# The strict mask of the stick-breaking heads: from a product on TensorE to an addition on VectorE

**Profiler page.** How to read it: one execution, slowest core, us unless ns; L and a number is a source line. 1 busy time by engine, 2 the same in 40 slices (tenths; PEclk the granted TensorE clock), 3 DMA queues, 4 the chain that set the end, 5 groups by cost and what they waited for, 6 DMA issues and landing times.

```text
span 1179.5 us, 21096 instructions
## 1 busy us (share of the span) xinstructions
PE 1166.5 (99%) x7590; PEld 1073.4 (91%) x7590; DVE 745.6 (63%) x1398; ACT 638.7 (54%) x1003; POOL 681.0 (58%) x593
## 2 busy tenths in 40 slices
PE   8999999999999999999999999999999999999997
PEld 7999999889999999988888889878999999998886
DVE  7888877658787878623251375644878777862325
ACT  6665556548665656533252365444866565653324
POOL 2435555327877777666744332612787777766672
PEclk9999999999999999999999999999999999999999
DMA  7222222112333223223233211311233332323211
GB/s 274 102 107 76 103 73 73 41 67 102 114 107 107 107 104 109 90 107 106 73 106 115 83 72 37 143 37 36 101 114 107 107 107 103 111 90 107 106 73 72
DMA packets 17336, 114.05 MB, mean 97 GB/s; under 512 B 1920, under 2 KB 2304, under 8 KB 4608
## 3 DMA queue, kind: packets, MB, share of 16 engines
q1 hardware_dynamic: 16416, 110.40, 26.1%
q10 hardware_dynamic: 864, 2.88, 0.7%
HBM read 111.18 MB, written 2.10 MB: 96 GB/s over the span
## 4 chain that ended last, share of the span: by engine, by line
PE 93%; DVE 3%; ACT 2%; issue 2%; DMA 0%; DVEq 0%; SPq 0%; ACTq 0%
PE ps L2113 34%; PE ps L2161 17%; PE ps L1914 8%; PE ps L1771 7%; PE ps L1805 3%; PE ps L1833 3%; PE ps L2294 2%; PE ps L2274 2%; PE ps L1878 2%; PE ps L1822 2%; PE ps L1955 2%; PE ps L2198 1%; PE ps L1883 1%; PE ps L1941 1%; PE ps L1713 1%
## 5 line engine op out<-in xcount | busy, mean ns | idle before, releaser
L349 POOL TENSOR_TENSOR w_lo<-w_raw,w_hi 128x512 fp32r<-128x512 f32 (+2 forms) x169 | 256.8, 1550 | 275.8 <-ACT w_hi L473 219.8
L407 POOL TENSOR_TENSOR w_lo<-w_raw,w_hi 128x512 fp32r<-128x512 f32 x120 | 152.8, 1295 | 85.4 <-ACT w_hi L740 66.8
L473 ACT ACTIVATE w_hi<-w_raw 128x2048 fp32r<-128x2048 f32 (+1 forms) x53 | 95.3, 1799 | 166.5 <-PE ps L2161 129.5
L407 POOL TENSOR_TENSOR s_lo<-s_raw,s_hi 128x512 fp32r<-128x512 f32 x120 | 154.7, 1321 | 0.0
L1458 DVE TENSOR_TENSOR hT_lo<-region,hT_hi 128x2048 fp32r<-128x2048 f32 (+1 forms) x22 | 58.9, 2686 | 138.7 <-ACT hT_hi L816 138.7
L2161 PE MATMUL ps<-w_hi,hT_hi 128*128 128x512 f32 x288 | 112.2, 390 | 0.3
L2161 PE MATMUL ps<-w_hi,hT_lo 128*128 128x512 f32 x288 | 112.1, 389 | 0.0
L2161 PE MATMUL ps<-w_lo,hT_hi 128*128 128x512 f32 x288 | 112.1, 389 | 0.0
L740 ACT ACTIVATE w_hi<-w_raw 128x1536 fp32r<-128x1536 f32 x40 | 59.5, 1487 | 71.8 <-PE ps L2113 71.8
L2113 PE MATMUL ps<-hT_hi,w_hi 128*128 128x256 f32 x320 | 90.8, 284 | 0.0
L2113 PE MATMUL ps<-hT_hi,w_lo 128*128 128x256 f32 x320 | 90.6, 283 | 0.0
(11 more groups left out here) (324 smaller groups left out, 3581.3 us busy)
## 6 DMA issues: line engine op xcount, KB each, us to landing
w_raw<-weights SPq DMA_DIRECT2D x99, 1024.0 KB, 4.8
gain<-gains ACTq DMA_DIRECT2D x4, 512.0 KB, 4.2
x<-x_in SPq DMA_DIRECT2D x3, 512.0 KB, 7.4
out<-region SPq DMA_DIRECT2D x3, 512.0 KB, 2.6
w_raw<-weights SPq DMA_DIRECT2D x2, 384.0 KB, 5.6
w_raw<-weights SPq DMA_DIRECT2D x1, 768.0 KB, 8.6
cst<-consts SPq DMA_DIRECT2D x1, 640.0 KB, 10.3
region<-masks SPq DMA_DIRECT2D x1, 576.0 KB, 11.4
```

Of the source, the lines that this page charges most:

```text
L349: ins = pool.tensor_tensor(w_lo[:, slot, cols], w_raw[:, slot, cols], w_hi[:, slot, cols].bitcast(f32), ALU.subtract)
L407: return pool.tensor_tensor(dst, raw, high.bitcast(f32), ALU.subtract)
L473: sc.activation(w_hi[:, slot, 0:used], w_raw[:, slot, 0:used], ACT.Copy).then_inc(w_hi_ready, 1)
```

**Timings so far.**

| what | value |
|---|---|
| time, median of 3 | 1181.46 us |
| profiled execution, its own time | 1181.35 us (span 1179.5 us) |
| TensorE / VectorE / ScalarE / GpSimd busy, of the span | 99% / 63% / 54% / 58% |
| chain that ended last | TensorE 93%, VectorE 3%, ScalarE 2% |
| granted TensorE clock, stretch of the units | 1.00 throughout |
| starts of the scores of units 6, 7, 8, 9, 10, 11 | 683.75, 688.25, 692.82, 697.52, 702.96, 709.49 us |
| ScalarE's three activations of unit 8 | 693.93 to 695.96 us |
| VectorE on unit 8: sum, scan, subtraction, copy | 695.99 to 699.26 us |
| VectorE, addition or copy of 128x128 from PSUM | 0.28 to 0.29 us |
| final norm: scaling of tile 2, then the last quarter's addition | 1172.96 (0.75 us), 1173.62 (0.41 us) |

**Reference program.**

```python
z = jnp.einsum('bqhd,bkhd->bhqk', q[:, q0:kl] * scale, k[:, :kl], preferred_element_type=jnp.float32)
mask = causal_mask(q0, kl, strict=True)                      # kpos < qpos
log_keep = jnp.where(mask, jax.nn.log_sigmoid(-z), 0.0)
a = jnp.where(mask, jnp.exp(z + log_keep + reverse_exclusive_cumsum(log_keep)), 0.0)
return jnp.einsum('bhqk,bkhd->bqhd', a.astype(v.dtype), v[:, :kl])
...
return rms_norm(x, final_norm_g)      # x / sqrt(mean(x^2) + eps) * g, row by row
```

**Patch.** The second product into the last 128 columns of the scores is gone. VectorE adds the mask to these columns in PSUM, in place, and a new semaphore, d_masked, tells ScalarE. The addition for unit 0 stands before the loop, that for unit n+1 at the end of VectorE's turn for unit n. In the final norm, the scaling of tile 2's second half is issued after the last quarter's addition and the two small variance operations.

```diff
@@ ScalarE, stick-breaking loop
                     p, i, m, w = d_unit(n)
-                    sc.wait_ge(d_scores, n + 1)
+                    sc.wait_ge(d_masked, n + 1)
@@ VectorE, stick-breaking loop
+            def mask_scores(n):
+                p, i, m, w = d_unit(n)
+                ve.wait_ge(d_scores, n + 1)
+                diagonal = ps[:, m, w - 128:w]
+                ve.tensor_tensor(diagonal, diagonal, mask_bf[:, M_STRICT:M_STRICT + 128], ALU.add).then_inc(d_masked, 1)
+
+            mask_scores(0)
             for n in range(16):
...
                 if n == 14:
                     refine(0, 4)
+                if n < 15:
+                    mask_scores(n + 1)
@@ VectorE, final norm
             for t in range(NT):
                 add_to_x(W_ALL - 2, t)
-                if t >= 1:
+                if t in (1, 2):
                     scale_back(t - 1)
                 if t == NT - 1:
                     add_last_quarter(W_ALL - 2)
...
                     own.link(ve.scalar_tensor_tensor(half_var[:, 7:8], ss[:, 8:9], -0.5 / DM, half_var[:, 7:8],
                                                      ALU.mult, ALU.add))
+                    scale_back(t - 1)
@@ TensorE, stick-breaking loop
                 pe.matmul(ps[:, m, 0:w], qk[:, 2 * p + m, i * 128:(i + 1) * 128], dk[:, 2 * p + m, 0:w],
-                          start=True, stop=False)
-                pe.matmul(ps[:, m, w - 128:w], ident_bf[:, :], mask_bf[:, M_STRICT:M_STRICT + 128],
-                          start=False, stop=True).then_inc(d_scores, 1)
+                          start=True, stop=True).then_inc(d_scores, 1)
```

More of the change, by code:

```diff
@@ L210, in trunk_program @@
                              "q_scaled", "kv_scaled", "c_roped"))
-        d_q, d_scores, d_soft, d_sp, d_arg, d_exp, d_turned, d_copied, d_pv, d_out = (
-            sem(n) for n in ("d_q", "d_scores", "d_soft", "d_sp", "d_arg", "d_exp", "d_turned", "d_copied", "d_pv", "d_out"))
+        d_q, d_scores, d_masked, d_soft, d_sp, d_arg, d_exp, d_turned, d_copied, d_pv, d_out = (
+            sem(n) for n in ("d_q", "d_scores", "d_masked", "d_soft", "d_sp", "d_arg", "d_exp", "d_turned", "d_copied", "d_pv", "d_out"))
         front_added, front_squared, front_scaled, rstd_ready = (
```

**Effect.** Run time went up by 0.52%.

The changed kernel took 1187.76 us, median of 5 runs (1187.33 to 1188.63), against 1181.51 us before in the same comparison (1181.36 to 1181.8): a ratio of 1.0052, 95% interval 1.0041 to 1.0064. It is slower by 6.2 us. The profiled execution took 1187.53 us, with a span of 1185.7 us against 1179.5 us.

What follows compares the result with a forecast made beforehand. TensorE, 99% busy, was taken to bound the kernel. 1181.5 + 5.1 (delay) - 0.7 (shorter units) - 0.2 (final norm) = 1185.7, plus room for TensorE's slow restart: 1186.2 us, between 1182.8 and 1188.8.

Steps and rivals of the forecast that it cites:

- The price of the mask products: On TensorE, dropping the mask products saves about 0.12 us a unit, 1.9 us for sixteen; 0.7 us counted after unit 10.
- The delay: ScalarE waits for VectorE's queued addition; from unit 6 to 9 this grows to 4.6 to 5.6 us, reaching TensorE at unit 10.
- The final norm: In VectorE's final norm, the moved addition frees a few tenths of a us; 0.2 us taken off in the sum.
- The restart of TensorE: Some room for TensorE restarting slowly, added to the sum of 1185.7 us to give 1186.2 us.
- The way to the other side: VectorE's order absorbs the addition in its idle time, only product savings count: 1179.3 us; faster was given 0.08.

**Why the prediction was right, and 1.6 us short.**

The main cause of the 6.2 us is the place of the mask addition in VectorE's order. It stood behind all of VectorE's work for the unit before, and ScalarE's activations now waited for it, where they used to run beside that work. A unit with 512 keys became serial, 5.6 to 6.1 us against TensorE's 4.5 to 4.7. ScalarE's delay grew from 1.67 us at unit 6 to 5.61 at unit 9 and reached TensorE at unit 10 as a latent copy 5.6 us late. With the addition replaced by an operation on one column in the same place, and the mask product put back, the kernel still took 1187.93 us, against 1181.44 for the kernel before; with the addition only moved ahead of the copies, it took 1184.50. The second part of the loss, 1.46 us, is TensorE's lower clock after its wait.

Point by point:

- **The price of the mask products.** Forecast at about 0.12 us a unit; the traces show 0.11 before the wait and 0.57 us for the five units after it (forecast 0.7). What was saved before the wait was lost in it, as forecast: a gain on an engine that then waits for something else counts only from the last such wait on.
- **The delay.** Forecast at 4.6 to 5.6 us with 5.1 in the sum, measured 5.6. For units 6, 7, 8 and 9 the forecast was 0.9, 2.4, 3.7 to 4.7 and 4.6 to 5.6; measured are 1.67, 3.07, 4.76 and 5.61. The surplus began in unit 5, whose scan took 1.79 us instead of 1.07. In both kernels it ran beside GpSimd's weight subtraction (680.47 to 686.14 us in the changed kernel); before, it began 0.24 us ahead of the end of one of GpSimd's instructions, now 0.97 us ahead. Unit 7's scan fell from 2.26 to 1.59 us. The forecast had no term for such shifts, so that the delay came out at the upper end of its range is in part chance. It also had the delay land at unit 10 alone: TensorE had already waited 0.79, 0.95 and 0.53 us for late copies of turned weights and was 2.1 us late when it came to the latent copy.
- **The final norm.** Forecast 0.2 us, shown 0.33 in two traces; with the norm's order changed alone the kernel took 1181.24 us, too near to 1181.44 to be told apart.
- **The restart of TensorE.** This is the step that was mis-sized: "some room for TensorE restarting slowly" had 0.5 us, with no row behind it, and it cost 1.46. Of the 1.6 us by which the forecast was short, 1.0 lies here and 0.5 in the delay. Nine products ran at 1.2 GHz after the 3.62 us wait. With products whose result nothing reads put into the wait, the time fell from 1187.76 to 1186.40 us and the clock stayed at 2.4 GHz. The Trainium skill, "TensorE: Matmul & The Clock Gate", section "What's actually happening", says that the clock has these two levels and that a throttle sets it by how busy TensorE has been; the trace agrees on the levels, with granted clocks of 0.50 and 1.00 and steps of 0.32 and 0.17 us.
- **The way to the other side.** The strongest rival, that VectorE's idle time would absorb the addition, for 1179.3 us, failed on the order. The idle time was there (2.08 us in each long unit), but it was the wait for ScalarE, which itself waited for the addition.

**What to carry to other kernels.**

Before work moves to an engine with idle time, look at which instruction it will stand behind in that engine's order and who waits for it: here an engine 63% busy became the limit of four units through one 0.29 us operation that closed a ring between two engines. To cost such a move, add up the whole ring (mask 0.3, ScalarE 2.1, VectorE 3.2 us) and compare it with the period of the engine that sets the pace. A wait that TensorE hadn't known before can cost its half clock as well, 1.46 us here; count it apart.

**What the runs showed of the hardware.**

The fall of the clock isn't settled by the length of the wait alone: it fell after a wait of 2.47 us (the addition moved ahead of the copies) and of 3.62 us (the changed kernel), and stayed at 1.00 after one of 3.42 us (an operation on one column in the addition's place). With that operation one execution took 1186.56 us, and that is the profiled one with the clock at 1.00; the other three took 1187.86 to 1188.14. With the addition moved, two of ten took 1182.83 and 1182.94 us and the others 1183.85 to 1185.11. So it is likely, though only one execution of each kernel was profiled, that a loss of about 1.4 us which comes and goes widens the times of these kernels; what decides it wasn't tried.

A scan of 512 columns took 1.22 to 1.23 us where GpSimd was idle, and 1.44 to 2.27 us beside GpSimd's weight subtraction. What it loses goes by where it begins. In all six kernels unit 7's scan ended 1.08 to 1.09 us after the end of the GpSimd instruction (1.26 to 1.31 us long) during which it began, so it seems to have waited for that instruction to end: it took 2.26 us where 1.18 us of the instruction were left (the kernel before) and 1.44 where 0.36 were left (the addition moved ahead of the copies). And unit 5's scan of 384 columns, which with the addition moved began 0.09 us before such an end, took 0.96 us, as without GpSimd. The Trainium skill, "SBUF — State Buffer", section "SBUF: two separate sides", says that VectorE and GpSimd share a port pair that one of them holds for a whole instruction, and that a VectorE instruction with two inputs in SBUF contends for it; the times of these scans agree with that, though no run moved GpSimd's work away.
